# Runs of four visits per weight load, and bfloat16 copies of down columns for layer one and gate and up columns for layer two of a two-layer mixture-of-experts kernel

## The chip, the cores and the metric

The kernel runs on the 8 NeuronCores of one Trainium2 chip (cores 0 to 3 are one die, 4 to 7 the other). Each core computes one of the 8 batch items; the cores exchange nothing. The metric is the device time of the slowest core in microseconds. The engines of a core are TensorE (PE), VectorE (DVE), ScalarE (ACT), GpSimd (POOL) and SyncE (SP), with 16 DMA engines between them and memory. In this document layers are counted from zero, as the code does.

## What is computed

Two layers, each a mixer and then a mixture of experts (MoE). Layer zero's mixer is a chunked gated MLP, layer one's is windowed attention with rotary angles, a sink and 256 context tokens. The reference, cut to what matters:

```python
def moe(h, w_router, b_router, w_gate, w_up, w_down):
    s = jax.nn.sigmoid((h @ w_router).astype(jnp.float32))
    sb = s + b_router.astype(jnp.float32)
    ...   # best of 4 groups of 4 experts by its two highest scores
    _, idx = lax.top_k(jnp.where(in_group, sb, -jnp.inf), TOP_K)      # TOP_K = 2
    w = jnp.take_along_axis(s, idx, axis=-1)
    w = w / jnp.sum(w, axis=-1, keepdims=True)
    ...
    for e in range(N_EXPERTS):                                         # 16
        y = (jax.nn.silu(h @ w_gate[e]) * (h @ w_up[e])) @ w_down[e]   # 1024 -> 512 -> 1024
        out = out + gates[..., e:e + 1] * y
    return out

def reference(x, c, ctx, c_ctx, ada_w, ada_b, ...):
    for i in range(DEPTH):                                             # 2
        sh1, sc1, g1, sh2, sc2, g2 = adaln(c, ada_w[i], ada_b[i])
        ...
        y = chunk_gmlp(h, ...) if i == 0 else window_gqa(h, hc, ...)
        x = x + g1 * y
        h2 = modulate(rmsnorm(x, norm2_g[i]), sh2, sc2)
        ...
        x = x + g2 * moe(h2, ...)      # layer 0 also for the 256 context tokens
    return rmsnorm(x, final_g)
```

A core has 2048 tokens of x and 256 of context: 2304 tokens and 4608 expert assignments in layer zero, 2048 and 4096 in layer one.

## The kernel before

Six stages follow one another on each core: the stream (layer zero's mixer, `stage_stream`), the experts of layer zero (`stage_moe`), the projections of layer one (`stage_qkv`), attention (`stage_attend`), the experts of layer one (`stage_moe`) and the end (`stage_finish`). Each engine's instructions stand in the order in which the code writes them, and semaphores (`Ev`, whose `up` and `landed` count and whose `at` gives the value to wait for) hold one engine back for another. No scheduler moves anything. GpSimd issues one DMA queue (called software_dynamic, q0, in the profile), SyncE another (hardware_dynamic, q1). A transfer that changes float32 into bfloat16 is issued by GpSimd.

**Experts.** `route` picks two experts per token and sorts the assignments by expert. Each expert gets as many visits as it needs of up to 128 rows; the program is fixed at 51 visits in layer zero and 47 in layer one (`VIS`), and visits that no expert needs are run all the same, without a load, at the end. A visit gathers its 128 rows (L1074), transposes them, and makes the products with gate, up and down (L1116; 16 and 8 matmuls of 512 columns), then stores 512 KB of y (SyncE). TensorE's order (around L1125 to L1170) is: gate of v+1, transposes of a of v, up of v+1, row transposes of v+2, down of v.

**Weights.** One expert's weights are 128 rows of 12288 columns: 8192 of gate and up (`GU`), 4096 of down. They lie in SBUF as bfloat16 in six slots (`S`) and a seventh that holds expert 0 (`KEPT`) for the whole stage. Visits of one expert form runs of `RUN` = 3; only the first visit of a run loads (an indirect DMA at L1055, gate and up and then down, into slot v % 6; a visit that loads nothing has indices out of bounds, which move nothing). The slot of v was last used by the run that began at v-6, so GpSimd, before it issues the gather and the gate and up load of v, waits for the up product of v - 6 + RUN - 1, and before the down load for the down product of the same visit:

```python
if v >= S:
    e.wait_ge(E.up_mm.sem, E.up_mm.at((layer, v - S + RUN - 1)))
```

GpSimd issues in the order: rows of v, gate and up of v, down of v-1.

**Where the weights come from.** In layer zero the loads read the float32 inputs and cast. In layer one they read bfloat16 copies in DRAM (`C.wgu`, `C.wdn`), which `cast_rows` (L1240) makes of the 15 experts behind expert 0: six experts' rows in the stream (48 rows of all 12288 columns behind every second of the ada_w pieces 16 to 47) and nine in attention (one expert, 128 rows, in each of the first nine blocks). The pieces' own loads (L389, `pb_wa`) stand in the same GpSimd queue. In attention a block ends with an addition on GpSimd (L1677), behind which GpSimd issues the next block's copy and SyncE issues the block's stores. VectorE writes h rows (L1873) into three buffers in batches of four rows, in blocks 5 and 6, 9 and 10, 13 and 14, and SyncE stores them (L1637); row j waits for the store of row j-3.

## Time and profile before

| | us |
|---|---|
| three runs, median (lowest to highest) | 2587.31 (2586.26 to 2593.98) |
| profiled execution | 2587.92 |
| its slowest span, core 3 | 2586.3 |
| its fastest span, core 5 | 2520.6 |

The stages of core 3, from its timeline: stream to 723, route to 782, visits of layer zero to 1313, projections and attention to 2080, route to 2137, visits of layer one to 2465, end to 2586.

How the page is read: its digits are busy tenths in 40 equal slices, here of 64.7 us. A group's idle time stands with what ended it. The chain that ended last reaches back only over the last 4% of the span here, so the stages are read from waits, the timeline and the transfers. A DMA queue's row gives its packets, bytes and the time that its packets took as a share of 16 engines over the window.

### The profile page before, as it was taken

To read this page: it belongs to the slowest core of one execution; us is meant where nothing else is said; L and a number is where in the kernel's file an instruction comes from. 1 tells how busy PE (TensorE), PEld (TensorE's weight loads), DVE (VectorE), ACT (ScalarE), POOL (GpSimd) and SP (SyncE) were. 2 spreads that over 40 slices of the span, in tenths; PEclk is the share of its full clock that TensorE was granted. 3 is DMA by queue.
4 is the path that set the end of the run, shared out by engine and by line. 5 is a ranking of instruction groups with operands and counts; after the bars stand their busy time and mean duration, and the time that the engine had idled before them with its cause. 6 is when DMAs were issued, how large, how long until landed. Compare 5 with 4: busy or idle time off the path is not lost. (4 is left out here: it accounts for less than half of the span.)

```text
span 2586.3 us, 36629 instructions; the slowest of 8 cores (2520.6 to 2586.3 us)
## 1 busy us (share of the span) xinstructions
PE 1662.9 (64%) x11104; PEld 932.3 (36%) x11104; DVE 857.5 (33%) x1534; ACT 828.6 (32%) x1357; POOL 653.9 (25%) x625
## 2 busy tenths in 40 slices
PE   2657889888717657464824565785858518887900
PEld 1424555554313323232413454343424314443500
DVE  1103434444471111111214676122313262222358
ACT  2313444443102112111214442463626302332323
POOL 2020000111004322222345542011101104443367
PEclk9877998999758888877966787686868758998955
DMA  9995665555608999999576441999992107999578
GB/s 179 161 143 118 136 134 127 127 111 114 159 21 172 189 194 198 192 187 196 135 185 222 153 141 47 181 125 136 140 135 67 61 21 249 311 304 315 149 257 303
DMA packets 117249, 420.06 MB, mean 162 GB/s; under 512 B 32080, under 2 KB 33872, under 8 KB 106192
## 3 DMA queue, kind: packets, MB, share of 16 engines
q0 software_dynamic: 72432, 266.61, 55.7%
q1 hardware_dynamic: 44640, 151.10, 16.5%
q8 instruction: 109, 1.79, 0.3%
q14 instruction: 68, 0.56, 0.1%
HBM read 782.46 MB, written 142.15 MB: 357 GB/s over the span
## 5 line engine op out<-in xcount | busy, mean ns | idle before, releaser
L1116 PE MATMUL ps<-pc_wall,pcv_hTv 128*128 x1568 | 411.9, 411 | 159.7 <-DMA pc_wall<-wgu,pc_lidx 140.4
L1116 PEld LDWEIGHTS ps<-pc_wall,pcv_hTv 128*128 128x128 bf16 x1568 | 158.8, 104 | 354.2 <-issue 231.2
L1074 POOL DMA_INDIRECT pc_ring<-h2d,pc_gid x98 | 94.4, 963 | 540.6 <-PE ps L1125 365.8
L1116 PE MATMUL ps<-pc_wall,pcv_AT 128*128 x784 | 193.5, 391 | 25.8 <-DVE pcv_AT L1231 22.1
L1832 ACT ACTIVATE pe_PT<-ps 128x512 bf16<-128x512 f32 x312 | 163.9, 601 | 125.7 <-PE ps L1726 125.2
L1192 ACT ACTIVATE pcv_hTv<-ps 128x1024 bf16<-128x1024 bf16 x98 | 100.4, 1024 | 296.7 <-PE ps L1125 292.3
L1237 DVE COPY pcu_ysb<-ps 128x512 f32<-128x512 f32 x98 | 67.8, 692 | 279.2 <-DMA yd<-pcu_ysb 146.8
L1198 ACT ACTIVATE pcv_sg<-ps 128x512 bf16<-128x512 f32 x98 | 58.5, 597 | 308.7 <-PE ps L1116 257.5
L389 POOL DMA_DIRECT2D pb_wa<-ada_w x40 | 22.4, 560 | 511.6 <-PE ps L437 348.1
L486 PE MATMUL ps<-pb_hTg,pb_win 128*128 128x256 bf16 x1152 | 136.0, 281 | 19.4 <-DMA pb_win<-a_w_in 11.6
L520 PE MATMUL ps<-pb_wout,pb_prodT 128*128 128x512 bf16 x576 | 136.7, 398 | 16.5 <-DVE pb_tmp L701 16.5
L1677 POOL TENSOR_TENSOR pe_xb<-pe_xb,pe_tmpf 128x1024 f32<-128x1024 f32 x16 | 43.0, 2685 | 397.3 <-DVE pe_tmpf L1861 397.3
L489 PE MATMUL ps<-pb_win,pb_hTg 128*128 128x512 bf16 x576 | 131.6, 390 | 12.6 <-DMA pb_win<-a_w_in 12.6
L1782 PE MATMUL ps<-pd_v,pe_PT 128*128 128x65 bf16 x1248 | 96.8, 206 | 62.6 <-DVE pe_otok L1891 60.2
L1231 DVE COPY pcv_AT<-ps 128x512 bf16<-128x512 bf16 x98 | 41.5, 423 | 269.5 <-PE ps L1152 230.8
L486 PEld LDWEIGHTS ps<-pb_hTg,pb_win 128*128 128x128 bf16 x1152 | 114.5, 101 | 39.3 <-issue 22.9
L1224 DVE TENSOR_TENSOR pcv_A<-ps,pcv_sg 128x512 bf16<-128x512 f32 x98 | 67.8, 691 | 152.2 <-PE ps L1116 106.3
L1726 PE MATMUL ps<-pd_qT,pd_kT 64*128 64x256 bf16 x624 | 93.6, 321 | 30.9 <-ACT pe_PT L1832 14.3
L1116 PEld LDWEIGHTS ps<-pc_wall,pcv_AT 128*128 128x128 bf16 x784 | 75.6, 100 | 101.1 <-issue 36.4
L1782 PEld LDWEIGHTS ps<-pd_v,pe_PT 128*128 128x128 bf16 x1248 | 76.7, 104 | 86.2 <-issue 69.4
L1211 ACT ACTIVATE pcu_ysb<-ps 128x512 f32<-128x512 f32 x98 | 58.3, 594 | 148.2 <-DMA yd<-pcu_ysb 130.6
L1531 PE MATMUL ps<-pd_hTg,pd_wq 128*128 128x256 bf16 x800 | 96.8, 277 | 0.0
(252 smaller groups left out, 2683.3 us busy)
## 6 DMA issues: line engine op xcount, KB each, us to landing
yd<-pcu_ysb SPq DMA_DIRECT2D x98, 512.0 KB
pb_wa<-ada_w POOLq DMA_DIRECT2D x40, 512.0 KB, 5.5
wgu_bf<-wgu POOLq DMA_DIRECT2D x9, 2048.0 KB, 88.5
wgu_bf<-wgu POOLq DMA_DIRECT2D x16, 768.0 KB, 9.5
xd<-pb_xr SPq DMA_DIRECT2D x18, 512.0 KB, 3.8
pd_xb<-xd SPq DMA_DIRECT2D x18, 512.0 KB
wdn_bf<-wdn POOLq DMA_DIRECT2D x9, 1024.0 KB, 100.4
pb_xin<-x SPq DMA_DIRECT2D x16, 512.0 KB, 5.0
```

Of the source, the lines that this page charges most:

```text
L486: m = e.matmul(out[:, q * 256:(q + 1) * 256], w_in[:, c, k, j * 128:(j + 1) * 128], hTg[:, k, :], start=(k == 0), stop=(k == 7))
L489: m = e.matmul(out[:, :], hTg[:, k, x[3] * 128:(x[3] + 1) * 128], w_in[:, c, k, :], start=(k == 0), stop=(k == 7))
L520: m = e.matmul(C.ps[6 + half][:, :], prodT[n % 2][:, j, :], w_out[:, j, half * 512:(half + 1) * 512], start=(j == 0), stop=(j == 15))
L1074: E.rows_in[v % RING].landed(e.indirect_dma_start(out=ring[:, v % RING, :], out_offset=None, in_=C.h2d, in_offset=bass.IndirectOffsetOnAxi ...
L1116: return e.add_instruction(mybir.InstMatmult(name=nc.get_next_instruction_name(), engine=mybir.EngineType.PE, ins=[rhs, e.lower_ap(lhsT, f ...
L1192: E.hT_done.up(e.activation(out=hTv[v % 2][:], in_=ps_bf16(C, 4)[:, :], func=AF.Copy), (layer, v))
L1224: E.a_done.up(e.tensor_tensor(out=A[v % 2][:], in0=C.ps[2 * (v % 2) + 1][:, :], in1=sg[v % 2][:], op=ALU.mult), (layer, v))
L1237: E.y_dve.up(e.tensor_copy(out=ysb[v % 2][:, 512:1024], in_=C.ps[7][:, :]), (layer, v))
L1531: m = e.matmul(C.ps[2 + r % 3][:, q * 256:(q + 1) * 256], wq[:, k, 2 * w[1] + q, :], h[:, k, :], start=(k == 0), stop=(k == 7))
L1726: m = e.matmul(C.ps[bank][:, col:col + 256].rearrange("p (c n) -> p c n", c=2), C.kT[p, hk, kc:kc + 128], C.qT[p, 2 * hk:2 * hk + 2, i * 1 ...
L1782: m = e.matmul(C.ps[5][:, slot * 65:(slot + 1) * 65], PT[g % 2][:, bank, col:col + 128], C.v_sb[:, vt, hk, :], start=(bi == 0), stop=(bi = ...
L1832: p_done.up(e.activation(out=PT[g % 2][:, bank, :], in_=C.ps[bank][:, :], func=AF.Exp, scale=0.125), (g, bank))
```

## The change

Three things. `RUN` goes from 3 to 4. The inputs are split otherwise: expert 0 has an array of its own (`wkept`), loaded with one DMA, and `wgu` and `wdn` hold the 15 others, so that both layers address them alike. The bfloat16 copies are of other columns: the down columns of layer zero, copied in the stream (60 rows of 4096 columns behind each of the pieces 16 to 47), and the gate and up columns of layer one, copied in attention (one expert in each of the first 15 blocks). Layer zero's gate and up and layer one's down are read as float32 and cast by the load. Each layer has its own event for its copies, and GpSimd waits for it ahead of the first load, which is new in layer zero.

```diff
-    C.wgu = nc.dram_tensor("wgu_bf", [(NE - KEPT) * 128, GU], BF16, kind="Internal").ap()
-    C.wdn = nc.dram_tensor("wdn_bf", [(NE - KEPT) * 128, EW - GU], BF16, kind="Internal").ap()
+    C.wdn0 = nc.dram_tensor("wdn0_bf", [LOADED * 128, EW - GU], BF16, kind="Internal").ap()
+    C.wgu1 = nc.dram_tensor("wgu1_bf", [LOADED * 128, GU], BF16, kind="Internal").ap()
...
-                if p >= 16 and p % 2 == 0:
-                    cast_rows(C, e, (p - 16) // 2 * CAST_ROWS, CAST_ROWS)
+                if p >= 16:
+                    cast_rows(C, e, 0, C.wdn0, C.I.wdn[0], (p - 16) * CAST_ROWS, CAST_ROWS)
...
-RUN = 3
+RUN = 4
...
-EARLY_CAST = 6
-CAST_ROWS = EARLY_CAST * 128 // 16
+LOADED = NE - KEPT
+CAST_ROWS = LOADED * 128 // 32
...
-    wgu, wdn = (C.wgu, C.wdn) if layer == 1 else (I.wgu[0], I.wdn[0])
+    wgu, wdn = (C.wgu1, I.wdn[1]) if layer == 1 else (I.wgu[0], C.wdn0)
...
-            if layer == 1:
-                e.wait_ge(E.w_cast.sem, E.w_cast.at((NE - KEPT) * 128))
+            e.wait_ge(E.w_cast[layer].sem, E.w_cast[layer].at(LOADED * 128))
...
-def cast_rows(C, e, r, n):
-
-    rows, src = slice(r, r + n), slice(KEPT * 128 + r, KEPT * 128 + r + n)
-    C.M.w_cast.landed(e.dma_start(out=C.wgu[rows, :], in_=C.I.wgu[1][src, :], max_dma_last_dim=8192), (r + n, 0))
-    C.M.w_cast.landed(e.dma_start(out=C.wdn[rows, :], in_=C.I.wdn[1][src, :], max_dma_last_dim=8192), r + n)
+def cast_rows(C, e, layer, dst, src, r, n):
+
+    C.M.w_cast[layer].landed(e.dma_start(out=dst[r:r + n, :], in_=src[r:r + n, :], max_dma_last_dim=8192), r + n)
...
             for i in range(16):
-                if KEPT + EARLY_CAST + i < NE:
-                    cast_rows(C, e, EARLY_CAST * 128 + i * 128, 128)
+                if i < LOADED:
+                    cast_rows(C, e, 1, C.wgu1, C.I.wgu[1], i * 128, 128)
                 e.wait_ge(x_in[i % 6].sem, x_in[i % 6].at(i))
```

What the program's order shows. On GpSimd in the stream, at ada_w piece 16 (L389, afterwards L390), before:

```order
L389 DMA pb_wa_74<-ada_w 128x2048
L394 DMA pbt_adab_87<-adab 2x256
L1243 DMA wgu_bf<-wgu 192x2048
L1244 DMA wdn_bf<-wdn 96x2048
L383 DMA msc<-pbt_m_91 2x256
L389 DMA pb_wa_75<-ada_w 128x2048
L394 DMA pbt_adab_88<-adab 2x256
L383 DMA msc<-pbn_m_92 2x256
L389 DMA pb_wa_74<-ada_w 128x2048
```

The same place afterwards:

```order
L390 DMA pb_wa_74<-ada_w 128x2048
L395 DMA pbt_adab_87<-adab 2x256
L1242 DMA wdn_bf<-wdn 128x1920
L384 DMA msc<-pbt_m_91 2x256
L390 DMA pb_wa_75<-ada_w 128x2048
L395 DMA pbt_adab_88<-adab 2x256
L1242 DMA wdn_bf<-wdn 128x1920
L384 DMA msc<-pbn_m_92 2x256
L390 DMA pb_wa_74<-ada_w 128x2048
```

A pair of copies behind every second piece has become one smaller copy behind every piece.

On GpSimd at the end of attention (the additions of the last blocks, then the first gathers of layer one), before:

```order
L1677 TENSOR_TENSOR pe_xb_14336<-pe_xb_14336,pe_tmpf 128x1024
L1677 TENSOR_TENSOR pe_xb_14337<-pe_xb_14337,pe_tmpf 128x1024
L1629 UNCONDITIONAL_BRANCH
L1049 UNCONDITIONAL_BRANCH
L1052 DMA pc_cbf<-cbf 128x384
L1074 DMA pc_ring<-h2d,pc_gid 128x1024
L1055 DMA pc_wall<-wgu_bf,pc_lidx 128x8192
L1074 DMA pc_ring<-h2d,pc_gid 128x1024
L1055 DMA pc_wall<-wgu_bf,pc_lidx 128x8192
L1055 DMA pc_wall<-wdn_bf,pc_lidx 128x4096
```

Afterwards:

```order
L1242 DMA wgu_bf<-wgu 512x2048
L1673 TENSOR_TENSOR pe_xb_14336<-pe_xb_14336,pe_tmpf 128x1024
L1673 TENSOR_TENSOR pe_xb_14337<-pe_xb_14337,pe_tmpf 128x1024
L1625 UNCONDITIONAL_BRANCH
L1050 UNCONDITIONAL_BRANCH
L1053 DMA pc_cbf<-cbf 128x384
L1074 DMA pc_ring<-h2d,pc_gid 128x1024
L1056 DMA pc_wall<-wgu_bf,pc_lidx 128x8192
L1074 DMA pc_ring<-h2d,pc_gid 128x1024
L1056 DMA pc_wall<-wgu_bf,pc_lidx 128x8192
L1056 DMA pc_wall<-wdn,pc_lidx 128x4096
```

The copy that stood behind the additions of the first blocks only now stands ahead of block 14's too, and layer one's down load reads the float32 input. The place of every gather and load in the visits is the same in both; what changes there is only which visit's product each waits for.

## Rows read from the trace of the kernel before

**Rows 1.** The page: DMA busy tenths, one engine group, one issue group.
```profile
DMA  9995665555608999999576441999992107999578
...
L1074 POOL DMA_INDIRECT pc_ring<-h2d,pc_gid x98 | 94.4, 963 | 540.6 <-PE ps L1125 365.8
...
wgu_bf<-wgu POOLq DMA_DIRECT2D x9, 2048.0 KB, 88.5
```

**Rows 2.** Span and mean granted clock of each core.
```profile
core 0: 2561.9 us, clock 0.804
core 1: 2562.3 us, clock 0.804
...
core 3: 2586.3 us, clock 0.803
```

**Rows 3.** Waits of core 3: us in total, times, longest.
```profile
PE ps L1116 <- DMA pc_wall<-wgu,pc_lidx: 140.4, 15, 12.8
...
PE ps L1116 <- DMA pc_wall<-wgu_bf,pc_lidx: 18.7, 7, 4.3
```

**Rows 4.** PE timeline, layer zero: start, us, line, operation, [idle before <-releaser].
```profile
1072.06 3.23 PE L1116 MATMUL ps<-pc_wall,pcv_hTv 128*128 x8 [12.83 <-DMA pc_wall<-wgu,pc_lidx]
...
1098.77 3.52 PE L1116 MATMUL ps<-pc_wall,pcv_hTv 128*128 x8 [12.13 <-DMA pc_wall<-wgu,pc_lidx]
...
1124.23 3.57 PE L1116 MATMUL ps<-pc_wall,pcv_hTv 128*128 x8 [11.52 <-DMA pc_wall<-wgu,pc_lidx]
```

**Rows 5.** PE timeline, layer one: gate products with and without waits.
```profile
2274.87 1.89 PE L1116 MATMUL ps<-pc_wall,pcv_hTv 128*128 x8
...
2280.72 1.89 PE L1116 MATMUL ps<-pc_wall,pcv_hTv 128*128 x8
...
2339.68 3.57 PE L1116 MATMUL ps<-pc_wall,pcv_hTv 128*128 x8 [4.26 <-DMA pc_wall<-wgu_bf,pc_lidx]
...
2356.63 1.89 PE L1116 MATMUL ps<-pc_wall,pcv_hTv 128*128 x8 [2.57 <-DMA pc_wall<-wgu_bf,pc_lidx]
...
2371.75 3.49 PE L1116 MATMUL ps<-pc_wall,pcv_hTv 128*128 x8 [3.23 <-DMA pc_wall<-wgu_bf,pc_lidx]
```

**Rows 6.** DMA of core 3, 776 to 1262 us (layer zero).
```profile
DMA packets 22715, 90.59 MB, mean 186 GB/s; under 512 B 9888, under 2 KB 9888, under 8 KB 18080
...
q0 software_dynamic: 16784, 68.72, 83.6%
q1 hardware_dynamic: 5904, 21.50, 11.2%
```

**Rows 7.** DMA of core 3, 1072.1 to 1248.7 us (layer zero, two-visit experts).
```profile
DMA packets 7680, 33.70 MB, mean 191 GB/s; under 512 B 3040, under 2 KB 3040, under 8 KB 5866
...
q0 software_dynamic: 5556, 25.89, 87.0%
```

**Rows 8.** DMA of core 3, 2125 to 2420 us (layer one).
```profile
DMA packets 21178, 81.92 MB, mean 278 GB/s; under 512 B 9440, under 2 KB 9440, under 8 KB 17056
...
q0 software_dynamic: 15680, 61.64, 72.7%
```

**Rows 9.** Waits of PE, 0 to 735 us (stream).
```profile
PE ps L437 <- DMA pb_wa<-ada_w: 35.2, 4, 12.7
```

**Rows 10.** Copies L1243 of the stream, 160 to 215 us: issue to landing.
```profile
DMA to landing us min/median/max: 8.7/11.9/12.4
```

**Rows 11.** Stores L1637 of h rows, 1770 to 1825 us: issue to landing.
```profile
DMA to landing us min/median/max: 19.1/24.8/30.5
```

**Rows 12.** Waits of VectorE's h rows L1873, 1730 to 1920 us.
```profile
  DMA h2d<-pe_hrow: 43.2, 2
```

**Rows 13.** The same line, 1990 to 2050 us.
```profile
  DMA h2d<-pe_hrow: 6.1, 1
```

**Rows 14.** Store L344 of an h row, 280 to 300 us (stream).
```profile
DMA to landing us min/median/max: 13.0/13.0/13.0
```

**Rows 15.** GpSimd's timeline, 2080 to 2140 us: first gather of layer one.
```profile
2128.77 1.02 POOL L1074 DMA_INDIRECT pc_ring<-h2d,pc_gid x1 [47.67 <-DVEq L954]
```

More of the change, by code:

```diff
@@ L112, in emit_program @@
     I.rb_bc = din("rb_bc", [128, 16])
-    I.wgu = [din("wgu%d" % l, [NE * 128, GU]) for l in range(2)]
-    I.wdn = [din("wdn%d" % l, [NE * 128, EW - GU]) for l in range(2)]
+    I.wgu = [din("wgu%d" % l, [LOADED * 128, GU]) for l in range(2)]
+    I.wdn = [din("wdn%d" % l, [LOADED * 128, EW - GU]) for l in range(2)]
+    I.wkept = [din("wkept%d" % l, [KEPT * 128, EW]) for l in range(2)]
     I.nrow = din("nrow", [2, D])
@@ L923, in route @@
     step(e.tensor_tensor(out=q2, in0=q2, in1=bst, op=ALU.subtract), "l1")
-    step(e.tensor_scalar(out=w, in0=w, scalar1=128.0, scalar2=C.ctab[:, 397:398] if layer == 1 else C.ctab[:, 345:346], op0=ALU.mult, op1=ALU.add), "l2")
+    step(e.tensor_scalar(out=w, in0=w, scalar1=128.0, scalar2=C.ctab[:, 397:398], op0=ALU.mult, op1=ALU.add), "l2")
     step(e.scalar_tensor_tensor(out=w, in0=w, scalar=-float(NO_ROW), in1=q2, op0=ALU.add, op1=ALU.mult), "l3")
@@ L972, in __init__ @@
         self.w_kept = Ev(nc, "c_w_kept", K)
-        self.w_cast = Ev(nc, "c_w_cast", K)
+        self.w_cast = [Ev(nc, "c_w_cast%d" % i, K) for i in range(2)]
         self.w_gu = [Ev(nc, "c_w_gu%d" % i, K) for i in range(S)]
@@ L1050, in _ @@
         def _(e):
-            w_rows = e.to_reg(((NE - KEPT) if layer == 1 else NE) * 128 - 1)
+            w_rows = e.to_reg(LOADED * 128 - 1)
             E.tab_in.landed(e.dma_start(out=C.cbf[:], in_=I.cbf), (layer, 1))
@@ L1130, in gate @@
                 if v == 0:
-                    e.wait_ge(E.w_kept.sem, E.w_kept.at((layer, KEPT - 1, 1)))
+                    e.wait_ge(E.w_kept.sem, E.w_kept.at((layer, KEPT - 1)))
                 e.wait_ge(E.w_gu[v % S].sem, E.w_gu[v % S].at((layer, v)))
@@ L1237, in _ @@
                 E.y_dve.up(e.tensor_copy(out=ysb[v % 2][:, 512:1024], in_=C.ps[7][:, :]), (layer, v))
-def cast_rows(C, e, r, n):
-    rows, src = slice(r, r + n), slice(KEPT * 128 + r, KEPT * 128 + r + n)
-    C.M.w_cast.landed(e.dma_start(out=C.wgu[rows, :], in_=C.I.wgu[1][src, :], max_dma_last_dim=8192), (r + n, 0))
-    C.M.w_cast.landed(e.dma_start(out=C.wdn[rows, :], in_=C.I.wdn[1][src, :], max_dma_last_dim=8192), r + n)
+def cast_rows(C, e, layer, dst, src, r, n):
+    C.M.w_cast[layer].landed(e.dma_start(out=dst[r:r + n, :], in_=src[r:r + n, :], max_dma_last_dim=8192), r + n)
 def kept_load(C, e, layer, x):
-    slot, rows = slot_cols(C.wall[layer], S + x), slice(x * 128, (x + 1) * 128)
-    C.M.w_kept.landed(e.dma_start(out=slot[:, 0:GU], in_=C.I.wgu[layer][rows, :]), (layer, x, 0))
-    C.M.w_kept.landed(e.dma_start(out=slot[:, GU:EW], in_=C.I.wdn[layer][rows, :]), (layer, x, 1))
+    C.M.w_kept.landed(e.dma_start(out=slot_cols(C.wall[layer], S + x), in_=C.I.wkept[layer][x * 128:(x + 1) * 128, :]), (layer, x))
 def gathers(C, e, ev, yb, n, ring, t):
@@ L2064, in _prep @@
         "rb_bc": f(np.broadcast_to(g["router_b"][None, :], (128, 16))),
-        **{"wgu%d" % l: f(rows[l][:, 0:GU]) for l in range(2)},
-        **{"wdn%d" % l: f(rows[l][:, GU:EW]) for l in range(2)},
+        **{"wkept%d" % l: f(rows[l][0:KEPT * 128]) for l in range(2)},
+        **{"wgu%d" % l: f(rows[l][KEPT * 128:, 0:GU]) for l in range(2)},
+        **{"wdn%d" % l: f(rows[l][KEPT * 128:, GU:EW]) for l in range(2)},
         "nrow": f(g["norm2_g"]),
```

## The prediction

> **What bounds the kernel now.** First the picture of the whole span: the row of DMA digits, 64.7 us each and counted from 0, is full through the first expert stage (slices 12 to 18), through most of attention (25 to 29) and through much of the second expert stage (34 to 36) [rows 1]. Then TensorE's waits: on core 3, the slowest, 140.4 us go to gate and up weights of layer zero and 18.7 us to those of layer one [rows 3]. Cores 0 and 1 end 24 us earlier [rows 2]. The timeline shows the shape of the wait. In layer zero, where experts have two visits, the gate product of each new expert starts 26.7 and 25.5 us after the last one and has waited some 12 us for its weights [rows 4]. In layer one the same distance is 17.0 and 15.1 us, and a visit without a wait takes 5.85 us, so two would take 11.7 [rows 5]. Both stages are bound by transfers, layer zero much more. After such a wait the first eight matmuls take 3.5 us instead of 1.9: TensorE is granted its lower clock for a while [rows 4, 5].
>
> **The price of a load.** Two windows give it. A load of one expert is 256 packets of 8 KB or more, so 776 to 1262 us holds (22715 - 18080) / 256 = 18.1 loads, with 47 row gathers, in 83.6% of 486 us = 406 us of GpSimd's queue [rows 6]. The window 1072.1 to 1248.7 holds 7.1 loads and 14 gathers in 87.0% of 176.6 us = 154 us [rows 7]. Both agree with 19.2 us a load from float32 and 1.24 us a gather. In layer one 295 us hold 16.1 loads and 44 gathers in 72.7% = 214 us [rows 8]; less 44 x 1.24, a load from bfloat16 costs 9.9 us. A store of y costs 11.2% of 486 us / 41 = 1.33 us [rows 6], so each visit adds 2.6 us of transfers. Price follows source bytes. Down is a third of an expert's columns: layer zero's load becomes 12.8 + 3.3 = 16.1 us (3.1 less), layer one's 6.6 + 6.4 = 13.0 us (3.1 more).
>
> **Number of loads.** Routing the reference's inputs by its own formulas gives visits of 128 rows per expert. Loads with runs of three are, for cores 0 to 7, 16, 16, 17, 18, 17, 16, 16, 17 in layer zero and 15, 15, 15, 16, 15, 16, 17, 16 in layer one; core 3's agree with the packets above. With runs of four it is 15 everywhere, but 16 on core 3 in layer zero.
>
> **Layer zero.** Core 3: 2 loads x 19.2 + 16 x 3.1 = 88 us, on transfers that are busy some 0.97 of the time (83.6% and 11.2% in [rows 6], 87.0% of one queue alone in [rows 7]), so 91 us off. Core 1: (19.2 + 15 x 3.1) / 0.97 = 68 us off. The loads stay the later bound: an expert with three visits now needs 16.1 + 3 x 2.6 = 24 us of transfers against 17.6 us of products.
> Against this stands what a run of four costs: slot and row of visit v are now released by the up product of v-3, before it was v-4. Behind that wait on GpSimd stand the row gather, the gate and up load and the down load of the visit before, and TensorE waits for them. With two visits per expert v-3 is the expert before the last, done while the last one's weights still land: no cost. With three, v-3 is the first visit of the last expert. Its up ends 3.5 + 0.2 + 1.9 = 5.7 us after its gate product starts (slow first product in [rows 4], the rest as in [rows 5]), then two issues of 1.0 us [rows 1] and their gaps: some 8 us. The queues have by then 3.3 us of down, two gathers and a store left, about 7. I take 2 us of idle transfers (bounds 0 and the whole visit, 5.9) for each loaded expert with three or more visits: 12 on core 1, 6 on core 3. So core 1 gains 68 - 24 = 44 us and core 3 91 - 12 = 79 us.
>
> **Layer one.** Three visits need 9.9 + 7.8 = 17.7 us of transfers now, just the 17.6 us of products, so nothing covers the dearer load. 15 x 3.1 / 0.97 = 48 us more on core 1. On core 3 it is 14 x 3.1 / 0.97 = 45 us, and the expert with four visits falls from two loads (30 us with its visits) to one (23): 38 us more. The release costs nothing here, since 6.4 us of down and 3.8 us of small transfers outlast the 8 us. The bounds are 0 for experts with three visits, if products hid them (29 us on core 1), and 4.5 us a load, if the slower down packets also hold up row gathers and y stores (70 us).
>
> **Stream.** The copies in it shrink from 16 x 48 rows of 12288 columns to 32 x 60 of 4096, 17% less, and in smaller pieces. TensorE waits 35.2 us for ada_w pieces there, which stand behind copies in GpSimd's queue; a pair lands in 9 to 12 us [rows 9, 10]. Ahead of piece 19 stand two pairs now (18 us) and three small copies then, each 42% of a pair (3 x 3.8 = 11 us): 6 us off, bounds 0 and 12. The new wait for the copies ahead of layer zero's first load costs nothing: the last copy is issued with the last ada_w piece, ahead of the kept expert's load, and behind it the whole end of the stage and the route still pass.
>
> **Attention.** Copies: nine experts' 12288 columns before, 15 times 8192 now, one per block up to block 14, 11% more. Before, a copy landed 88.5 us after its issue, and ten experts' worth (with the kept one) filled slices 25 to 29, 323 us, 32 us each [rows 1]. That costs through one place: VectorE writes h rows into three buffers, and a store beside copies lands after 19 us or more [rows 11], so it stood still twice, 43.2 us in all, in the first two batches; in the third, without copies, it stood 6.1 us [rows 12, 13]. Now copies hardly pile up (two thirds of 32 us against blocks of some 27), but copy 14 is issued just as the third batch's first store. The nearest row is a store beside one lone copy in the stream, 13.0 us [rows 14]: the third batch loses 9 us, the second wins 7, the first stays. +2 us, bounds -14 and +16. The wait for the copies ahead of layer one's loads is free: GpSimd stands 47.7 us there for the route [rows 15], longer than a copy of 21 us takes.
> By the Trainium skill (DMA: Bandwidth & Descriptors, Queues, rings and completion order) each DMA engine takes turns between its queues, packet by packet. By it a store meets full sharing from a copy's first packet on, the third stall is as long as the others, and attention costs 16 us instead of 2; the stream's 13.0 us speak for less.
>
> **Sum.** Core 3: 2586.3 - 79 + 38 - 6 + 2 = 2541. Core 1: 2562.3 - 44 + 48 - 6 + 2 = 2562, and core 0 is like it, 2 us lower. So the slowest core changes, and the new one has gained nothing. The profiled execution's time is 1.6 us over its slowest span, and 0.6 us over the median 2587.3: 2564 us.
>
> **Rivals.**
> 1. The forecast, 2564, with its own range 2550 to 2579. Chance 0.55.
> 2. The release leaves no gap in layer zero, or products hide part of layer one: 24 us off, 2540. For it: the queues' 7 us against 8. Against it: GpSimd issues in order, and down of v comes a visit later still. 0.15.
> 3. Full stalls in all three batches of attention: the third grows from 6.1 to 21.9 us, 16 instead of the 2 in the sum, 2564 + 14 = 2578. 0.08.
> 4. The gap is 4 us where I took 2: 12 x 2 = 24 us more on core 1, 2588, no change. 0.14.
> 5. Slower: the later release starves transfers in both layers. The price is a gap at each of core 1's 30 loads. The balance turns from 0.8 us a load over what I took; with 1.5 us it is 2564 + 45 = 2609. Against it: with two visits per expert, nine of core 1's experts in layer one, the release is early. 0.08.
> That the runs don't lengthen is no rival: the table of run starts is made from the same constant.
>
> **How the numbers follow.** About 0.3% (7.8 us) is what a measurement of this kernel can tell from no change. Cases 1, 2 and 3 lie below 2579.5: 0.78 less 0.02 for the tail of case 3, so faster 0.76. Case 4 and that tail: 0.16. Case 5: 0.08. The range leaves out case 5 and the lower tail of case 2: 2538 to 2592.
>
> **What would show it.** Right: in layer zero two-visit gates 21 to 22 us apart; in layer one 18 to 19 us; gate waits of layer zero well under 140 us on core 3 and those of layer one at 40 us or more; about 16 and 15 loads by packets; three stalls of VectorE at its h rows, the third near 15 us; core 0 or 1 slowest. Wrong: idle transfers inside the expert stages' first half, down products that wait for their weights, or layer one longer by more than 60 us.

## The result, and the profile after

The changed kernel takes **2570.14 us** (median of six runs, 2567.16 to 2642.26) where the kernel before takes 2591.64 in the same comparison (2586.26 to 2599.86). The ratio is 0.9906, with a 95% interval from 0.9881 to 0.9931: faster by 0.9%, some 24 us. The forecast was 2564 in a range of 2538 to 2592. The profiled execution took 2575.21 us. In some executions the cores of one die show a lower granted clock and take longer (2642.26 us is one of them): such executions are left out of every ratio here, and such cores out of every mean over cores and every stage length. One level below the total the forecast holds less well: the price and the number of the loads come out as forecast, the cost of the later release and the slowest core do not.

The page of the changed kernel, with the row of DMA digits (64.3 us each), and the groups that answer to [rows 1]; then the cores, which answer to [rows 2]:

```profile
DMA  9895676655706878997584418987675149999588
...
L1074 POOL DMA_INDIRECT pc_ring<-h2d,pc_gid x98 | 94.4, 964 | 537.2 <-PE ps L1125 369.1
...
wgu_bf<-wgu POOLq DMA_DIRECT2D x15, 2048.0 KB, 24.8
...
wdn_bf<-wdn POOLq DMA_DIRECT2D x32, 480.0 KB, 11.2
```

```profile
core 0: 2552.9 us, clock 0.803
core 1: 2502.3 us, clock 0.810
core 2: 2530.7 us, clock 0.810
core 3: 2573.6 us, clock 0.800
core 4: 2562.6 us, clock 0.807
core 5: 2537.2 us, clock 0.803
core 6: 2573.1 us, clock 0.804
```

Attention (slices 24 to 30) is no longer full of copies, and a copy of gate and up lands 24.8 us after its issue, where it took 88.5. The first half of the first expert stage (slices 12 to 15, `6878`) is not full any more: this is new, it is where the stage now loses, and the prediction had named it as a sign of being wrong. The slowest cores are 3 and 6, not 0 or 1. Now TensorE's waits on core 3, beside [rows 3]:

```profile
PE ps L1116 <- DMA pc_wall<-wgu,pc_lidx: 129.3, 16, 11.9
...
PE ps L438 <- DMA pb_wa<-ada_w: 34.4, 8, 10.2
PE ps L1116 <- DMA pc_wall<-wgu_bf,pc_lidx: 33.6, 11, 5.5
```

Layer zero still stands 129 us for its weights, layer one 33.6 instead of 18.7. The timelines of both layers where experts have two visits, beside [rows 4] and [rows 5] (start, length, line and operation, idle before):

```profile
1071.82 3.57 PE L1116 MATMUL ps<-pc_wall,pcv_hTv 128*128 x8 [11.93 <-DMA pc_wall<-wgu,pc_lidx]
...
1093.05 3.57 PE L1116 MATMUL ps<-pc_wall,pcv_hTv 128*128 x8 [6.60 <-DMA pc_wall<-wgu,pc_lidx]
...
1114.71 3.57 PE L1116 MATMUL ps<-pc_wall,pcv_hTv 128*128 x8 [7.40 <-DMA pc_wall<-wgu,pc_lidx]
...
2273.86 3.57 PE L1116 MATMUL ps<-pc_wall,pcv_hTv 128*128 x8 [4.84 <-DMA pc_wall<-wgu_bf,pc_lidx]
...
2290.64 1.89 PE L1116 MATMUL ps<-pc_wall,pcv_hTv 128*128 x8 [2.41 <-DMA pc_wall<-wgu_bf,pc_lidx]
...
2312.30 2.83 PE L1116 MATMUL ps<-pc_wall,pcv_hTv 128*128 x8 [2.98 <-DMA pc_wall<-wgu_bf,pc_lidx]
...
2333.20 3.57 PE L1116 MATMUL ps<-pc_wall,pcv_hTv 128*128 x8 [5.41 <-DMA pc_wall<-wgu_bf,pc_lidx]
```

Gates of new experts stand 21.2 and 21.7 us apart in layer zero (26.7 and 25.5 before) and 16.8, 21.7 and 20.9 us in layer one (17.0 and 15.1 before). The packets give the loads, as in [rows 6] and [rows 8]: (21879 - 17757) / 256 = 16.1 in layer zero (782 to 1205 us) and (19262 - 15411) / 256 = 15.0 in layer one (2087 to 2390 us).

```profile
DMA packets 21879, 83.41 MB, mean 197 GB/s; under 512 B 9778, under 2 KB 9778, under 8 KB 17757
...
q0 software_dynamic: 16093, 62.08, 74.5%
q1 hardware_dynamic: 5760, 20.97, 12.5%
```

```profile
DMA packets 19262, 76.09 MB, mean 251 GB/s; under 512 B 8416, under 2 KB 8416, under 8 KB 15411
...
q0 software_dynamic: 14178, 57.33, 80.4%
q1 hardware_dynamic: 5059, 18.43, 15.1%
```

**Where layer zero loses.** These windows of the changed kernel on core 3 each go from one expert's first gate product to the next one's. The next to last number is the DMA share. They have 2, 3, 4 and 2 visits:

```profile
842.50:865.20 22.70, 13.25 (x72) 6.37 (x73) 4.27 (x7) 4.89 (x7) 5.88 (x6) 0.80 1.00 217
865.20:894.00 28.80, 19.70 (x109) 9.68 (x109) 4.81 (x9) 5.92 (x9) 8.83 (x9) 0.86 0.79 175
894.00:928.60 34.60, 26.51 (x145) 12.98 (x145) 7.16 (x12) 8.47 (x12) 11.77 (x12) 0.85 0.75 181
...
1093.10:1114.70 21.60, 14.21 (x72) 6.71 (x73) 3.61 (x6) 4.22 (x6) 5.87 (x6) 0.82 1.02 235
```

In these windows the transfers are full with two visits, idle a fifth of the time with three and a quarter with four. GpSimd's timeline inside the third window shows why (its load lines L1056; after each wait come one visit's gather, gate and up load, and the last visit's down load):

```profile
901.59 0.96 POOL L1074 DMA_INDIRECT pc_ring<-h2d,pc_gid  x1 [14.56 <-PE ps L1125]
902.82 0.99 POOL L1056 DMA_INDIRECT pc_wall<-wgu,pc_lidx  x1 [0.27 <-issue]
904.08 0.99 POOL L1056 DMA_INDIRECT pc_wall<-wdn_bf,pc_lidx  x1 [0.27 <-issue]
907.44 0.97 POOL L1074 DMA_INDIRECT pc_ring<-h2d,pc_gid  x1 [2.37 <-PE ps L1125]
908.67 0.99 POOL L1056 DMA_INDIRECT pc_wall<-wgu,pc_lidx  x1 [0.27 <-issue]
```

TensorE's timeline has the gate products of this expert and the next:

```profile
893.99 3.57 PE L1116 MATMUL ps<-pc_wall,pcv_hTv 128*128 x8 [9.10 <-DMA pc_wall<-wgu,pc_lidx]
...
928.58 3.57 PE L1116 MATMUL ps<-pc_wall,pcv_hTv 128*128 x8 [8.09 <-DMA pc_wall<-wgu,pc_lidx]
```

The four-visit expert starts at 893.99; u is its first visit. GpSimd stood 14.56 us until the up product of u was done. (The row names L1125, the row transposes right behind that product. By the code the issue waits for the up product and for row transposes of an earlier visit, long done, so it is the up product.) What it issues then at 902.82 is the load of visit u+3, which moves nothing, since that visit is in the run. The next expert's load is that of u+4, waits for the up product of u+1, leaves at 908.67 and is used at 928.58. So the distance of two experts is 14.7 us from the first gate to this issue and 19.9 us from there to the use, 34.6, while the transfers are busy 0.75 of it. With three visits the load waits for the up product of u and leaves some 9 us after the gate.

### The profile page after: what moved, and what is told of

The parts are those of the page before. It is cut to its first block and busy times, and to the rows that moved or that the text cites. A ratio compares the mean times of both kernels' runs of the same rounds, so it can differ in the third digit from the quotient of the medians.

```text
span 2573.6 us, 36625 instructions; the slowest of 8 cores (2502.3 to 2573.6 us)
## 1 busy us (share of the span) xinstructions
PE 1667.0 (65%) x11104; PEld 935.0 (36%) x11104; DVE 861.8 (33%) x1534; ACT 827.8 (32%) x1357; POOL 651.6 (25%) x620
## 5 line engine op out<-in xcount | busy, mean ns | idle before, releaser
L1116 PE MATMUL ps<-pc_wall,pcv_hTv 128*128 x1568 | 417.9, 415 | 162.9 <-DMA pc_wall<-wgu,pc_lidx 129.3
L390 POOL DMA_DIRECT2D pb_wa<-ada_w x40 | 22.0, 551 | 519.8 <-PE ps L438 323.8
L487 PE MATMUL ps<-pb_hTg,pb_win 128*128 128x256 bf16 x1152 | 136.1, 281 | 19.7 <-DMA pb_win<-a_w_in 12.4
L521 PEld LDWEIGHTS ps<-pb_wout,pb_prodT 128*128 128x128 bf16 x576 | 58.5, 103 | 94.4 <-issue 37.0
## 6 DMA issues: line engine op xcount, KB each, us to landing
wgu_bf<-wgu POOLq DMA_DIRECT2D x15, 2048.0 KB, 24.8
```

The lines of the kernel that those rows point to most:

```text
L487: m = e.matmul(out[:, q * 256:(q + 1) * 256], w_in[:, c, k, j * 128:(j + 1) * 128], hTg[:, k, :], start=(k == 0), stop=(k == 7))
L521: m = e.matmul(C.ps[6 + half][:, :], prodT[n % 2][:, j, :], w_out[:, j, half * 512:(half + 1) * 512], start=(j == 0), stop=(j == 15))
L1116: return e.add_instruction(mybir.InstMatmult(name=nc.get_next_instruction_name(), engine=mybir.EngineType.PE, ins=[rhs, e.lower_ap(lhsT, f ...
```

## The experiments

Each kernel was timed beside the kernel before on one chip; e8_no14 was executed once. The profiled execution of each gives the lengths of its stages. The ratio is that of the slowest core. A single core's span has a standard deviation of 3 to 37 us between executions of one kernel, so beside the ratios I compare the mean over the eight cores. Its error is some 3 us, that of a difference of two some 4. The mean of the kernel before was 2559.0, 2547.6 and 2560.1 us on the chips of the three groups of runs.

**First group: runs of four alone, copies alone, the later release alone, and the changed kernel again.**

```diff
 # e1_run4, from the kernel before
-RUN = 3
+RUN = 4
 # e2_copies, from the changed kernel
-RUN = 4
+RUN = 3
 # e3_late, e2_copies with
-                    e.wait_ge(E.down_mm.sem, E.down_mm.at((layer, v - S + RUN - 1, 1)))
+                    e.wait_ge(E.down_mm.sem, E.down_mm.at((layer, v - S + RUN, 1)))
-                    e.wait_ge(E.up_mm.sem, E.up_mm.at((layer, v - S + RUN - 1)))
+                    e.wait_ge(E.up_mm.sem, E.up_mm.at((layer, v - S + RUN)))
```

> The kernel before with runs of four and nothing else: fewer loads at the old price, and slot and row released by the visit before last but one. Theory (a gap of idle transfers of 4 to 5 us at each loaded expert with three or more visits in layer zero, as the new kernel's trace shows in the first half of its stage): core 1 saves one load of 19.2 us and pays 12 x 4.5 = 54 us, core 3 saves two (38 us) in layer zero and one in layer one and pays 6 x 4.5 = 27 us. Slowest core near 2595 to 2610 us, ratio to before 1.002 to 1.008; transfers of layer zero's first half busy about 0.85 of the time instead of 0.99. Rival A (gap of 2 us, as predicted): core 1 +5, core 3 about -40: 2565 to 2575, ratio 0.993. Rival B (no gap): all cores 19 to 60 us off, 2545, ratio 0.985.

> The new kernel with runs of three again (run table and releases as before), so the copies' change alone. Theory: layer zero's loads 3.1 us cheaper each (core 3: 17 x 3.1 / 0.97 = 54 us, core 1: 51 us off), layer one's 3.1 us dearer (48 to 51 us), transfers of layer zero busy 0.97 or more throughout. Sum about -6 to +2 against before: ratio 0.997 to 1.001. Against the new kernel: without the gap (27 to 54 us) but with one or two more loads of 16 us in layer zero and one of 13 us in layer one on some cores: 0 to 15 us slower than the new kernel. Rival (the gap is nothing, the gain of the new kernel is the fewer loads): 30 us slower than the new kernel, ratio 1.003. Rival (the gap costs 5 us or more an expert and the longer runs hurt): faster than the new kernel by 10 us or more, ratio 0.987.

> The copies' change with runs of three, but slots and rows released as late as runs of four need (one visit later than runs of three need): the same loads as in e2_copies, so the difference between the two is the price of the later release alone. Theory: 4 to 5 us at each loaded expert with three or more visits in layer zero, 12 on core 1 and 6 on core 3, so 50 and 27 us in that stage, nothing in layer one: 20 to 45 us slower than e2_copies. Rival A (2 us each, as predicted): 12 to 24 us slower. Rival B (the later release costs nothing): equal within 8 us.

> The new kernel again on the chip of these runs: ratio 0.99 to before, as before. It also shows whether the late start of the expert stages on one die (first A of the third visit 24 to 30 us after the stage's start on one die, 15 us on the other) stays with a die or moves between executions: if it is the program's, the same die has it again; if it is the execution's, either.

| kernel | ratio to before (95%) | mean of cores, us | layer zero | layer one |
|---|---|---|---|---|
| before | | 2559.0 | 500.9 (506.0 on cores 0 to 3) | 321.3 (326.2 on cores 0 to 3) |
| e1_run4 | 0.9851 (0.9807 to 0.9894) | 2534.6 | 477.8 (cores 0 to 3) | 327.0 (cores 0 to 3) |
| e2_copies | 0.9928 (0.9882 to 0.9974) | 2557.1 | 452.2 | 368.5 |
| e3_late | 0.9970 (0.9923 to 1.0017) | 2567.6 | 461.6 | 369.6 |
| e0_again | 0.9839 (0.9792 to 0.9886) | 2540.1 | 443.7 | 364.6 |

Stage lengths are means over the cores, from the first gate to the last down product. **By the mean over the cores, runs of four alone give the whole gain**: 24.4 us against 18.9 for the whole change. **The copies' change alone gives 1.9 us**, nothing that can be told from the error: 48.7 us less in layer zero, 47.2 us more in layer one. By the slowest core, which is the metric, it is not nothing: e2_copies is 0.7% faster than before, clear of 1 (0.9928 where I had expected 0.997 to 1.001), e1_run4 1.5% and the changed kernel 1.6%. The slowest core of the kernel before is core 3, which has the most loads of layer zero, 18; e2_copies took its mean from 2601 to 2589 us.

The later release costs 2567.6 - 2557.1 = 10.5 us, nearly all in layer zero (9.4), and on core 1 3.2 us there (445.5 to 448.7, one profile each). The 10.5 lies below my theory (20 to 45), between rival B (within 8) and rival A (12 to 24), and with its error fits either. Rival B for e1_run4 (0.985) came nearest in the ratio, since the number of loads by itself is worth more there than I had charged for the gap: 133 loads become 121 over the eight cores in layer zero and 125 become 120 in layer one, so (12 x 19.2 + 5 x 9.9) / 8 / 0.97 = 36 us, less 10.5 = 26, where 24.4 were measured.

To see where the release costs, I took the distance of the first silu products (rows of pcv_A) of successive experts, third to fifteenth, over all cores, and the transfer time that falls in it:

```
layer zero, us per expert (transfer time)   2 visits     3 visits     4 visits
number of experts                           38           53           11
before                                      26.2 (25.8)  28.6 (28.6)  46.5 (47.0)
e1_run4                                     26.2 (26.0)  27.7 (26.8)  33.1 (29.6)
e2_copies                                   21.5 (21.0)  26.5 (24.8)  40.6 (40.6)
e3_late                                     22.5 (21.4)  26.6 (23.5)  43.7 (41.2)
changed kernel                              22.0 (21.0)  26.8 (23.6)  32.7 (26.3)
changed kernel again                        21.8 (20.9)  26.7 (23.2)  31.8 (26.0)
layer one
before                                      15.6 (15.3)  19.1 (18.5)  25.3 (25.0)
e2_copies                                   19.5 (19.5)  21.9 (21.8)  31.8 (32.2)
changed kernel                              19.4 (19.3)  21.5 (20.8)  25.1 (23.1)
```

On cores 0 to 3 alone e1_run4 has 26.4, 27.5 and 33.4 us in layer zero where before has 25.9, 29.4 and 44.7.

Idle transfers (distance less transfer time) are 3.2 us at an expert with three visits and 6.4 us at one with four in the changed kernel. But two things take part of it back. With the early release (e2_copies) 1.7 us are idle at three visits too. And where transfers idle, they are also quicker: the same three-visit expert needs 23.5 us of them in e3_late and 24.8 us in e2_copies, with the same loads. So the release costs 0.1 us at three visits, though it leaves 1.4 us more idle. The stage's 9.4 us stand elsewhere: 3.1 us (error 1.4) at each of the 11 experts with four visits and 1.0 us (error 0.6) at each of the 38 with two, about the same in sum. An expert with four visits falls by 11 to 13 us with runs of four and loads of 19 us (e1_run4), and by 8 to 9 us with loads of 16 us (e2_copies to the changed kernel), not by a whole load, because there the release is the chain shown above.

TensorE's waits show what the early release ran into. Lines of e2_copies on core 3 over the whole span (down products; VectorE's copy of y), then the first of them in the changed kernel:

```profile
L1116 PE MATMUL ps<-pc_wall,pcv_AT 128*128 x784 | 206.5, 411 | 64.0 <-DVE pcv_AT L1231 57.9
L1237 DVE COPY pcu_ysb<-ps 128x512 f32<-128x512 f32 x98 | 67.8, 692 | 310.4 <-DMA yd<-pcu_ysb 164.8
```

```profile
L1116 PE MATMUL ps<-pc_wall,pcv_AT 128*128 x784 | 189.8, 386 | 2.6 <-DVE pcv_AT L1231 2.6
```

By the mean over the cores TensorE waits in layer zero 103 us for weights at gate products and 30 us at down products in the kernel before, 41 and 71 in e2_copies, 117 and 3 in e3_late, 107 and 4 in the changed kernel. At the down products it waits for VectorE, which stands for a store of y to leave one of two buffers. So with loads released early the weights are there in time and the stores of y are late; released late, TensorE waits for the weights instead, and the two sums differ by only 8 us (112 and 120). Whether more buffers for y would turn the early release into time was not tried.

**Second group: what else stands in attention, and the price of the dearer down load.** The profile of the changed kernel still has VectorE's stalls at the h rows on core 3, beside [rows 12, 13], and a wait that the prediction didn't treat, at attention's start:

```profile
1750.48 1.23 DVE L1869 TENSOR_TENSOR pe_hrow<-peh_tmph,peh_bcs 128x1024 bf16<-128x1024 f32 x1 [16.92 <-DMA h2d<-pe_hrow]
...
1869.11 1.23 DVE L1869 TENSOR_TENSOR pe_hrow<-peh_tmph,peh_bcs 128x1024 bf16<-128x1024 f32 x1 [17.51 <-DMA h2d<-pe_hrow]
...
1978.46 1.23 DVE L1869 TENSOR_TENSOR pe_hrow<-peh_tmph,peh_bcs 128x1024 bf16<-128x1024 f32 x1 [12.79 <-DMA h2d<-pe_hrow]
```

```profile
1623.31 1.23 DVE L1852 SCALAR_TENSOR_TENSOR peh_bcg<-peh_bcg,peh_nrow 128x1024 f32<-128x1024 f32 x1 [39.69 <-DMA peh_nrow<-nrow]
```

```diff
 # e4_hrow4: every hrow and h_out of attention has four buffers
-    hrow = [R.t("hrow%d" % i, [128, D], BF16) for i in range(3)]
+    hrow = [R.t("hrow%d" % i, [128, D], BF16) for i in range(4)]
-                if j >= 3:
-                    e.wait_ge(h_out[j % 3].sem, h_out[j % 3].at(j - 3))
+                if j >= 4:
+                    e.wait_ge(h_out[j % 4].sem, h_out[j % 4].at(j - 4))
 # e5_bcast, SyncE: the four broadcast rows stand behind load(0) and load(1), then
+            for i in range(2, 6):
+                load(i)
 # e5_bcast, GpSimd, ahead of kept_load
+            e.wait_ge(bc_in.sem, bc_in.at(3))
 # e6_down1, GpSimd in the q/k/v stage, behind each tile's gathers; layer one loads down from wdn1_bf
+                if 1 <= n <= LOADED:
+                    cast_rows(C, e, 2, C.wdn1, C.I.wdn[1], (n - 1) * 128, 128)
 # e7_all: the three together
```

> The new kernel with four buffers for attention's h rows where it has three (and four store events), nothing else. Theory (VectorE stands at the fourth h row of each batch because its buffer's store has not landed, 17.0, 17.5 and 12.8 us on core 3, and this stands on the path of the stage): all three stalls vanish, attention 35 to 45 us shorter on every core less what the blocks then wait for each other, ratio to the new kernel 0.985 to 0.990. Rival (the stall is hidden, attention is bound by PE and ScalarE around it): stalls vanish, attention within 8 us of before. Rival (copies bound attention: 15 x 21 us = 315 us of transfers): they then end later than block 15 and layer one's first load waits for them; less than half of the gain.

> The new kernel with attention's broadcast rows ordered ahead of x tiles 2 to 5 on SyncE, and with layer one's kept expert and the copies held on GpSimd until these rows have landed. Theory: VectorE's first row (which needs the last broadcast) stands 48 to 69 us after the stage's first score, since 3 MB of kept weights, 2 MB of w_o and the first copies share the engines with it; with the reorder the first block's addition comes 20 to 30 us earlier and the stage is that much shorter, ratio to the new kernel 0.990. Rival (the first addition waits for w_o and the stage's transfers are its bound, wherever they stand): the copies end later by what is held, no gain, ratio 1.000 and perhaps a wait for copies ahead of layer one's loads.

> The new kernel with layer one's down columns copied to bfloat16 as well, one expert's 4096 columns per tile of the q/k/v stage, and loaded from there. Theory: a load of layer one falls by 3.1 us, so the stage loses the 36 to 54 us that it gained with the change (back to 305 to 330 us); the 15 copies are 10.6 us of transfers each, 160 us, into a stage whose transfers are free for some 130 of its last 210 us, so it grows by 5 to 25 us. Net 20 to 40 us faster than the new kernel, ratio to it 0.985 to 0.992. Rival (gathers of y stand behind the copies in GpSimd's queue, or the copies spill over into attention's start): the q/k/v stage and attention grow by 40 us or more together, ratio 1.00. Rival (the growth of layer one in the change is not the down load's price): layer one stays at 350 us or more.

> The last three edits together. If each bears on a stage of its own the gains add: 35 + 20 + 30 = 85 us faster than the new kernel, near 2485 us, ratio to before 0.957. If the copies of down in the q/k/v stage delay attention's first transfers, or fewer stalls leave the copies of gate and up late, less: 2510 to 2530 us.

| kernel | ratio to before (95%) | mean of cores, us | q/k/v | attention | layer one |
|---|---|---|---|---|---|
| before | | 2547.6 | 298.1 | 434.2 | 321.3 |
| changed (first profile) | 0.9906 (0.9881 to 0.9931) | | 298.3 | 435.5 | 362.6 |
| e4_hrow4 | 0.9751 (0.9732 to 0.9769) | 2493.7 | 300.0 | 393.9 | 358.3 |
| e5_bcast | 0.9848 (0.9811 to 0.9885) | 2516.7 | 298.3 | 416.4 | 359.3 |
| e6_down1 | 0.9943 (0.9924 to 0.9962) | 2535.0 | 346.8 | 435.4 | 315.1 |
| e7_all | 0.9717 (0.9704 to 0.9731) | 2478.3 | 348.4 | 373.5 | 317.6 |

One buffer more takes all three stalls away on every core, and attention is 435.5 - 393.9 = 41.6 us shorter, as the theory has it. The line in e4_hrow4 has no row for a store any more:

```profile
L1869 DVE TENSOR_TENSOR pe_hrow<-peh_tmph,peh_bcs x16: 1224/1225/3187, 1654.7 to 1946.4; 128x1024 bf16<-128x1024 f32 x16
its engine sat idle before it (us, times) until:
  DVE peh_tmph L1864: 3.3, 12
```

e5_bcast gives 19.1 us in attention, just under the 20 to 30 expected: VectorE no longer waits for its rows (its line L1855 there has no idle time), and the first addition to x comes 30 to 38 us after the stage's first score instead of 49 to 69. What is late next is the first projection's input, up to 6 us: the trace names the load of peh_wr, which GpSimd issues behind w_o. In e6_down1 layer one is 47.5 us shorter, which shows that the down load's price was the whole of what it had grown by, but the q/k/v stage is 48.5 us longer: the rival. There the stage's transfers fill up (share 0.98 and 1.01, next to last number; 0.64 and 0.45 in the changed kernel over the same 200 us), stores of x land after 15.4 us instead of 4.6, and gathers of y, which stand behind the copies in GpSimd's queue, after 14.5 instead of 5.8; ScalarE's wait for these gathers grows from 19.0 to 78.5 us on core 3. So copies of 160 us (an estimate, 15 times a third of 32 us) are not hidden in a stage that was half idle. That is also why e7_all has 0.9717 and not the 0.957 expected: the down copies in it give nothing.

```profile
1300.00:1400.00 100.00, 38.23 (x269) 29.36 (x270) 34.62 (x81) 32.18 (x49) 45.96 (x30) 0.64 0.98 185
1400.00:1500.00 100.00, 59.72 (x463) 46.83 (x461) 65.50 (x124) 36.09 (x56) 48.36 (x31) 0.80 1.01 215
```

Of e6_down1 from 1290 us to 1600:

```profile
wdn_bf<-wdn POOLq DMA_DIRECT2D x13, 1024.0 KB, 26.4
xd<-pd_xb SPq DMA_DIRECT2D x16, 512.0 KB, 15.4
...
pd_yb<-yd,fix_posi POOLq DMA_INDIRECT x26, 14.5
```

**Third group: the two edits without the third copy, the copy in the stream, the old copies, and copy 14.**

```diff
 # e9_h4_bc: the edits of e4_hrow4 and e5_bcast
 # e10_stream: e9_h4_bc, and in the stream behind each copy of layer zero's down
+                    cast_rows(C, e, 2, C.wdn1, C.I.wdn[1], (p - 16) * CAST_ROWS, CAST_ROWS)
 # e11_run4_h4_bc: the kernel before with RUN = 4 and the edits of e4_hrow4 and e5_bcast
 # e8_no14, from the changed kernel
-                if i < LOADED:
-                    cast_rows(C, e, 1, C.wgu1, C.I.wgu[1], i * 128, 128)
+                for r in ([0, 1] if i == 0 else [i + 1] if i + 1 < LOADED else []):
+                    cast_rows(C, e, 1, C.wgu1, C.I.wgu[1], r * 128, 128)
```

> The new kernel with the four h-row buffers and the reordered broadcasts together, and no third copy. Theory (the two stalls are apart in time and bear on one stage): 46 us and 24 us by the mean over the cores of the two runs alone, so 70 us below the new kernel, mean of the cores near 2472 us; slowest core 2495 to 2505 us, ratio to before 0.967. Since down's copies in the q/k/v stage cost there 50 us and gave back 45 in layer one, this is equal to e7_all within 10 us. Rival (attention is then bound by its copies, 15 x 21 = 315 us and the rest of its transfers): 20 us less gain.

> As e9_h4_bc, with layer one's down columns also copied to bfloat16, in the stream beside layer zero's (two small copies a piece of ada_w instead of one). Theory: layer one loses its 45 us again, the stream has 160 us more of transfers in a stretch whose transfers are busy 0.60 to 0.70, so most of it is hidden, and TensorE's 34 us of waits for ada_w grow by 10 to 30 us: 15 to 35 us faster than e9_h4_bc, ratio to before 0.957. Rival (each copy stands ahead of an ada_w piece in GpSimd's queue, and its time is paid in full, as in the q/k/v stage): the stream grows by 50 us or more and nothing is gained.

> The kernel before (its copies of nine experts' whole rows for layer one, none for layer zero) with runs of four, four h-row buffers and the reordered broadcasts. It tells whether the change of the copies is worth anything once attention is shorter. Theory (the copies' change moves 34 us from layer zero to layer one and no more): equal to e9_h4_bc within 8 us. Rival (nine whole copies of 32 us pile up while blocks last 24 us, and delay stores and layer one): 15 us or more slower than e9_h4_bc.

> The new kernel with two of the copies of gate and up at block 0 and so none at block 14; one look. Theory (copy 14, issued just ahead of the third batch's h rows, is what made the third stall 12.8 us where it was 6.1 us): the third stall falls back to 6 us on core 3, its first store lands within 4 us instead of 9.9, and the first batch's stays at 15 to 20 us. Rival (the third stall has another cause, such as the x tiles): it stays at 12 us or more. The time as a whole moves by less than 8 us.

| kernel | ratio to before (95%) | mean of cores, us | stream | layer zero | attention | layer one |
|---|---|---|---|---|---|---|
| e9_h4_bc | none | 2476.7 | 728.1 | 441.2 | 372.6 | 360.8 |
| e10_stream | 0.9601 (0.9542 to 0.9659) | 2463.3 | 751.8 | 440.3 | 374.3 | 324.4 |
| e11_run4_h4_bc | 0.9665 (0.9571 to 0.9760) | 2473.4 | 731.2 | 472.6 | 373.7 | 321.0 |
| e8_no14 | one execution, 2574.11 us | 2540.0 | 726.9 | 443.2 | 433.4 | 363.7 |

The two edits in attention add: 372.6 is 62.9 us below the changed kernel, 41.6 + 19.1 = 60.7 were due. e9_h4_bc has no ratio; by the means it lies 83.4 us under its chip's kernel before, e7_all 69.3 under its own, so leaving the third copy out is better by 14 us, a little more than the 10 that I allowed, with an error of some 6 us across two chips. **e11_run4_h4_bc, with the old copies, is as fast as e9_h4_bc with the new ones** (2473.4 and 2476.7): layer zero 31.4 us longer, layer one 39.8 shorter. That confirms on a shorter attention that, by the mean, the copies' change moves time and doesn't save it. The down copies of layer one in the stream cost 23.7 us there and give 36.4 back: e10_stream is the fastest of all, 13 us of the mean under e9_h4_bc (15 to 35 expected) and 10 under e11_run4_h4_bc. TensorE's wait for ada_w grew by 6 us only (rows of e10_stream below); stores of x in the stream land after 12.7 us instead of 5.3.

```profile
PE ps L440 <- DMA pb_wa<-ada_w: 40.3, 6, 11.0
```

With copy 14 moved away, the third stall is again what it was before, here in e8_no14 on core 3 (6.1 to 6.8 us on all eight cores). The first batch's stall, which I expected to stay at 15 to 20 us, is 21 to 23 us there:

```profile
1934.88 1.23 DVE L1869 TENSOR_TENSOR pe_hrow<-peh_tmph,peh_bcs 128x1024 bf16<-128x1024 f32 x1 [6.32 <-DMA h2d<-pe_hrow]
```

## Why the prediction was right, and where it was not

**Price of a load and of copies: right.** 3.1 us less per load in layer zero, 3.1 more in layer one. e2_copies, which changes nothing else on the loads, has 48.7 us less and 47.2 more, for 133 and 125 loads over eight cores: 2.9 and 3.0 us each. It is not even over the experts: in layer zero 4.7 us at two visits and 2.1 at three. In e6_down1 layer one falls back to 315.1 us.

**Number of loads: right**, by the packets, 16.1 and 15.0 on core 3.

**Gap of the later release: the mechanism right, the term wrongly spread.** "2 us of idle transfers for each loaded expert with three or more visits: 12 on core 1, 6 on core 3". With three visits it costs 0.1 us (e3_late less e2_copies), with four 3.1 us against the early release, and 6 us of transfers idle there in the changed kernel (32.3 where they need 26.2). I counted both kinds alike and never wrote down that with a run of four the release is the second visit of the same expert. With two visits I had "no cost", and e3_late has 1.0 us (error 0.6). The term was 24 us on core 1 and measured 3.2 there; the mean over the cores, by my rule 2 x 74 / 8 = 18.5 us, was 10.5. In layer one the release costs nothing that can be told (1.1 us), as forecast.

**Layer zero.** Predicted -79 on core 3 and -44 on core 1. The changed kernel's code of this stage has nine profiles here; their mean on core 3 is 455.6 us, so -75, and on core 1 429.1, so -60. In the changed kernel's own first profile it was -59 and -67. The kernel before has one profile here. The 16 us that core 1 gained beyond the forecast are near the 21 us by which the gap was set too high there; the -59 of core 3 lies within the spread of its nine profiles (443 to 472 us).

**Layer one.** Predicted +48 on core 1 and +38 on core 3; mean over the cores +41 (362.6 less 321.3), on core 3 +25 and on core 1 +26 in the first profile, +49 and +44 in the second. "Nothing covers the dearer load" holds for two visits (+3.8) and mostly for three (+2.4).

**Stream.** Predicted -6. In the first profile +1.0 (mean over cores); the ten profiles with these copies have 725.3 us against 730.3 in the two with the old ones (before and e11_run4_h4_bc). That is -5, but the ten differ by up to 10 us among themselves, so it is not shown. The place I named was wrong: TensorE's wait for ada_w pieces is 34.4 us as before (35.2, [rows 9]). Both new waits for copies are free, as forecast: from the stream's end to layer zero's first gate 60.4 us (60.6 before), from the last score to layer one's first gate 93.6 (92.6).

**Attention.** Predicted +2, with +9 for the third stall, -7 for the second and 0 for the first. Measured +1.3. The stalls went from 43.2 us for two and 6.1 for the third to 16.9, 17.5 and 12.8. So the third grew by 6.7 us, for the reason given (e8_no14), and the first shrank as well as the second. By the mean over the cores the three went from 22.2, 20.5 and 6.1 us to 17.3, 15.2 and 14.3. By the Trainium skill (DMA: Bandwidth & Descriptors, Queues, rings and completion order) the engines take turns between queues packet by packet; the rival built on it asked for a third stall as long as the others. On core 3 it is 12.8 us against 17.2, but over the cores it is nearly as long as the second (14.3 and 15.2), so the trace agrees with that part of the rival. What the rival priced wrong is the length: it let all three have the 21.9 us of before, and all are shorter now, so the sum of the stalls is 46.8 us where it was 48.8, and the forecast of little change holds. That these stalls are on the path at all, which the +2 took for granted, e4_hrow4 shows: 47.2 us of stall gone, 41.6 us of stage. What I didn't see is the larger wait beside them, 40 us of VectorE for its broadcast rows on core 3. It was there before (21 us on core 3), and attention's length on single cores moves by it.

**Which core is slowest: wrong, and the total owes its closeness to luck.** I let core 3 gain 45 us and core 1 nothing, and took the total from core 1. Over the executions of the first comparison core 3 takes 2561 us, core 6 2561 and core 1 2522; on the first group's chip core 3 takes 2563 and core 1 2550, where before had 2601 and 2563. So on one chip core 3 gained 38 us and core 1 13. Core 3 ends 20 us above my 2541 in the main because it started higher than the one profiled execution showed: its mean before is 2601, 2580 and 2603 us in the three groups, and I took 2586. Core 1 ends 12 to 40 us below my 2562: the gap that it doesn't pay, and layer one. These two misses have opposite signs, and the total is 6 us from the forecast because they cancel.

**The reading of the whole.** Summed over both layers, the forecast's own terms gave the copies next to nothing (48 - 48 us on core 1, 51 - 45 on core 3), the loads saved 20 and 47 us, and took off the gap, 24 and 12 us. By the means over the cores the copies give 2 us and the loads saved 36, so these terms were right; the gap was 10.5 where my rule gives 18.5. The step that failed is the size and the spread of the gap, and with it the choice of the slowest core.

**The signs.** Two-visit gates of layer zero 21 to 22 us apart, 16 and 15 loads and a third stall near 15 us came (12.8 on core 3, 14.3 by the mean). In layer one two-visit gates were to be 18 to 19 us apart and are 19.4 by the mean. Gate waits of layer one were to be 40 us or more on core 3 and are 33.6, in the second profile 22.9; those of layer zero, to be well under 140, are 129.3 and 97.0. By the mean over the cores layer zero's gate waits did not fall at all (103.4 to 106.5), though the stage is 53 us shorter: what went is the wait at down products (30.4 to 3.7), the wait for gathered rows (16.7 to 0.7) and busy time of TensorE (344 to 333, its granted clock 0.84 before and 0.87 after). In layer one 22 us came to the gate waits, 17 us to the waits for gathered rows (2.3 to 19.7), which the prediction had only as a bound, and 12 us to busy time (granted clock 0.96 before, 0.92 after), and 8 us went at down products. So gate waits alone do not measure the price of a load.

## What to carry over

A change that moves bytes from one transfer-bound stage to another is worth its difference, not its larger half: sum both stages, for each core, before any of it counts. A resource that is released later has to be followed for every length of run apart, from the product that frees it to the load that it lets go; the mean hides that the lengths pay differently. And a stall behind a ring of buffers, 47 us here, can be had back for one buffer of 2 KB per partition; it was worth more than the whole change.

## What the runs showed that I had not expected

- **Transfers get quicker as they idle.** Same loads, release one visit later: 24.8 us of transfer time per three-visit expert become 23.5. A gap in a full queue costs less than its length.
- **An expert stage starts late on one die, and in another execution on the other.** In the second profile of the changed kernel VectorE's first product of layer zero comes on core 3 after an idle time of 28.75 us that the trace ends outside the core, some 21 us after the first gate; on core 4, on the other die, it comes some 5 us after it:

```profile
812.38 0.69 DVE L1224 TENSOR_TENSOR pcv_A<-ps,pcv_sg 128x512 bf16<-128x512 f32 x1 [28.75 <-remote]
```

```profile
788.05 0.69 DVE L1224 TENSOR_TENSOR pcv_A<-ps,pcv_sg 128x512 bf16<-128x512 f32 x1 [14.14 <-ACT pcv_sg L1198]
```

  The third visit's product shows it in every profile, if cores with the same work are compared. On cores 2, 3, 6 and 7 expert 0 has three visits, so the third still uses the kept weights. It starts 14 to 16 us after the first gate on the two of one die and 22 to 33 us on the two of the other, in all fourteen profiles. The early two are cores 2 and 3 in the first profile of the changed kernel and 6 and 7 in the second. (On cores 0, 1, 4 and 5 the third visit needs the first loaded expert and starts 20 us or later everywhere.) It biases a comparison of single cores by some 10 us in this stage. What causes it stays open: nothing was tried on it.
- **Half-idle transfers are not free room.** 160 us of copies in the q/k/v stage, busy 0.64 and 0.45, cost 48.5 us; the same bytes in the stream, busy 0.60 to 0.70, cost 23.7. In the stream TensorE's waits named in the trace grew by a few us only; in the q/k/v stage ScalarE's wait for gathered rows grew by 60 us. Stores of x, on the other queue, land 2.4 times as late in the stream and 3.3 times as late in the q/k/v stage.
